# Projecting keys, values and half of the gate from the scaled input, with the shift added afterwards

## The edit

`HT` is first the input times (1 + scale) alone. Keys, values and the u half of the gate are projected from it, and so are the context's keys and values. The shift's chunks are loaded behind u0, u1 and the context; their product with the key/value weights becomes one row for the latent tokens and one for the context, spread over 128 partitions (`CORR`) and added to every key and value tile; their product with u0 and u1 becomes a bias per column (`UB`) of u's gelu. Then the shift is added to the 1,024 own columns of `HT` in place, 11 tiles on VectorE and 5 on ScalarE, and queries and g are projected as before. The 32 attention pairs now begin after four query groups and are put between the halves of 12 query groups, the 16 groups of g and 7 groups of `wo`. Normalization and mixing of g lie within these steps. A fifth weight buffer is added, the dummy matmuls are gone, the rotary tables and the columns of queries and keys are in another order, and the residual rows `X` are loaded after g in the order 0 to 4, 5, 6, 7.

```diff
-ADA = [4, 0, 5, 1, 6, 2, 7, 3, 12, 13, 14, 15, 16, 8, 9, 10, 11, 17, 18, 19, 20, 21, 22, 23]
+ADA = [4, 5, 6, 7, 0, 1, 2, 3] + list(range(8, 24))
...
+EARLY = [("kv", t) for t in range(6, NH)] + [("u", i) for i in range(9)] + [("ada", 0), ("u", 9), ("u", 10), ("u", 11), ("ada", 1), ("u", 12), ("u", 13), ("u", 14),
+         ("ada", 2), ("u", 15), ("ada", 3), ("ctx", 0), ("rows", 0), ("ctx", 1), ("spread", 0), ("spread", 1), ("cols", 0), ("cols", 1)]
+EBANK = {x: 6 + i % 2 for i, x in enumerate(EARLY)}
...
+G_ADA = {0: 12, 3: 13, 4: 14, 7: 15, 10: 16, 13: 17}
+G_BB = {1: 0, 2: 1}
+G_MIX = {5: (0, 0), 6: (0, 1), 8: (1, 0), 9: (1, 1), 11: (2, 0), 12: (2, 1), 14: (3, 0), 15: (3, 1)}
+W_MIX = {0: (4, 0), 1: (4, 1), 2: (5, 0), 3: (5, 1), 4: (6, 0), 5: (6, 1), 6: (7, 0)}
...
@@ SyncE, the residual rows @@
             e.wait_ge(p_g, 2 * NT)
             for t in range(5):
                 e.dma_start(out=X[:, t, :], in_=x_tm[t * 128:(t + 1) * 128, :]).then_inc(d_x[t], 16)
...
@@ GpSimd, loads @@
+            load("u0")
+            e.wait_ge(p_ada, ADA_NO[6])
+            load("u1")
...
+            e.wait_ge(p_ada, ADA_NO[7])
+            load("ada0")
+            e.wait_ge(a_ht, 8)
+            e.wait_ge(v_ht, 8)
+            load("ada1")
+            e.wait_ge(p_ada, ADA_NO[0])
+            load("ada2")
+            e.wait_ge(p_ada, ADA_NO[1])
+            load("ada3")
...
             e.wait_ge(p_ada, ADA_NO[2])
             load("q0")
...
@@ TensorE @@
             for q in range(4):
                 ada_chunk(4 + q, 7)
-                if q < 3:
-                    ada_chunk(q, 7)
-                else:
-                    for i in range(4):
...
-                            run(PS[6], [(HT[0][:, 0:128], HT[j % 4][:, 0:512]) for j in range(8)])
...
+            def u_group(i):
+                b, h, tg = EBANK["u", i], i // 2, i % 2
+                claim(b)
+                run(PS[b], [(wu[:, k, h % 4 * 128:(h % 4 + 1) * 128], HT[k][:, 128 + tg * 512:128 + (tg + 1) * 512]) for k in range(16)]).then_inc(p_u, 1)
+                free[b] = (v_u, i + 1)
...
+            wu = wu0 = weights(e, "u0")
+            for i in range(8):
+                u_group(i)
+            wu = wu1 = weights(e, "u1")
+            u_group(8)
+            ada_chunk(0, EBANK["ada", 0])
+            for i in (9, 10, 11):
+                u_group(i)
+            ada_chunk(1, EBANK["ada", 1])
+            for i in (12, 13, 14):
+                u_group(i)
+            ada_chunk(2, EBANK["ada", 2])
+            u_group(15)
+            ada_chunk(3, EBANK["ada", 3])
...
+            e.wait_ge(v_hs, 11)
+            e.wait_ge(a_hs, 5)
+            wq = weights(e, "q0")
...
@@ ScalarE @@
-                    act(HT[k], XTR[k % 8], AF.Identity, bias=MODCOL[0][:, k, 0:1], scale=MODCOL[1][:, k, 0:1]).then_inc(a_ht, 1)
+                    act(HT[k], XTR[k % 8], AF.Identity, scale=MODCOL[1][:, k, 0:1]).then_inc(a_ht, 1)
...
+                act(HT[k][:, 128:1152], HT[k][:, 128:1152], AF.Identity, bias=MODCOL[0][:, k, 0:1]).then_inc(a_hs, 1)
...
+                act(CAT[:, 8 + h, tg * 512:(tg + 1) * 512], UR[i], AF.Gelu_apprx_tanh, bias=UB[:, h:h + 1]).then_inc(a_ug, 1)
...
+                act(GG[t][:, half * 512:(half + 1) * 512], PS[b], AF.Copy).then_inc(a_gp, 1)
+                if half == 1:
+                    e.wait_ge(a_gp, gi + 1)
+                    act(GG[t], GG[t], AF.Gelu_apprx_tanh).then_inc(a_gg, 1)
...
@@ VectorE @@
+            for k in range(11):
+                e.tensor_scalar(out=HT[k][:, 128:1152], in0=HT[k][:, 128:1152], scalar1=MODCOL[0][:, k, 0:1], scalar2=None, op0=ALU.add).then_inc(v_hs, 1)
...
             def kv_out(t):
...
+                own.up(tt(RA[:, 256:512], src[:, 0:256], CORR[0][:, 0:256], ALU.add))
...
+                rope(RA[:, 256:512], 2, t, out, (v_kr, KT_NO[x]))
+                tt(V[t], src[:, 256:512], CORR[0][:, 256:512], ALU.add).then_inc(v_v, 1)
...
             for gi in range(2 * NT):
+                t, half, k, b = gi // 2, gi % 2, G_STEP + gi, 6 + gi % 2
+                if half == 1 and t >= 1:
                     g_inverse(t - 1)
+                at_first(k, True)
+                if half == 0 and t >= 1:
+                    g_stats(t - 1)
                 if gi in G_ADA:
+                    ada_take(G_ADA[gi], 13 - b)
+                elif gi in G_BB:
+                    g_offset(G_BB[gi], 13 - b)
+                elif gi in G_MIX:
+                    g_mix(*G_MIX[gi], 13 - b)
+                at_second(k)
```

More of the change, by code:

```diff
@@ L56 @@
 SUMS = {t: 1 + [(n, u) for _, n, u in F2[96:]].index((2, t)) for t in range(NT - 1)}
-TURN = [("wo", 0, t) for t in (7, 2, 3, 4)]
+TURN = [("mix", 7, 1), ("wo", 0, 7)]
 for n_ in (1, 2):
@@ L228, in build_program @@
         ONESB = small(BF16, [128])
-        SELB = small(F32, [128])
+        SELB = [small(F32, [128]) for i in range(2)]
+        LB = small(BF16, [16, 32])
+        UB = small(F32, [8])
         LF = small(BF16, [16, 32])
@@ L255, in build_program @@
         d_xt = sems(*["d_xt%d" % i for i in range(8)])
[L256 to L259, removed]
+        d_w = sems(*["d_w%d" % i for i in range(5)])
+        d_ctx = sems("d_ctx0", "d_ctx1")
+        d_rope, = sems("d_rope")
         d_gate = sems(*["d_gate%d" % i for i in range(4)])
@@ L302, in _ @@
             e.wait_ge(a_ht, 8)
-            e.dma_start(out=SELB, in_=selb).then_inc(d_late, 16)
+            for i in range(2):
+                e.dma_start(out=SELB[i], in_=selb[:, i * 128:(i + 1) * 128]).then_inc(d_late, 16)
             e.dma_start(out=LN1GT, in_=ln1_gT).then_inc(d_late, 16)
@@ L320, in _ @@
                 e.dma_start(out=X[:, t, :], in_=x_tm[t * 128:(t + 1) * 128, :]).then_inc(d_x[t], 16)
+            e.wait_ge(p_pv, NP)
+            e.dma_start(out=X[:, 5, :], in_=x_tm[5 * 128:6 * 128, :]).then_inc(d_x[5], 16)
+            e.wait_ge(v_cg, 16)
+            for t in (6, 7):
+                e.dma_start(out=X[:, t, :], in_=x_tm[t * 128:(t + 1) * 128, :]).then_inc(d_x[t], 16)
+            e.wait_ge(v_wox, WO_NO[0, NT - 1])
             e.dma_start(out=LN1G, in_=ln1_g.partition_broadcast(128)).then_inc(d_ln1, 16)
@@ L421, in _ @@
             e.wait_ge(p_ada, ADA_NO[10])
-            load("ada17")
+            load("g0")
             e.wait_ge(p_ada, ADA_NO[11])
+            load("ada12")
+            e.wait_ge(p_q, 16)
+            load("ada13")
+            for n in (14, 15, 16, 17):
+                e.wait_ge(p_ada, ADA_NO[n - 2])
+                load("ada%d" % n)
+            e.wait_ge(p_ada, ADA_NO[16])
             load("o0")
@@ L556, in _ @@
                     for t in range(6):
-                        ins = run(PS[t], [(HT[k][:, t * 128:(t + 1) * 128], wkv[:, k, :]) for k in ks], q == 0, ks[-1] == 15)
+                        ins = run(PS[KVB[t]], [(HT[k][:, t * 128:(t + 1) * 128], wkv[:, k, :]) for k in ks], q == 0, ks[-1] == 15)
                         if ks[-1] == 15:
                             ins.then_inc(p_kv, 1)
-                            free[t] = (v_v, t + 1)
+                            free[KVB[t]] = (v_v, KT_NO["k", t])
                 if q < 3:
@@ L574, in kv_last, with ctx_group @@
                 free[b] = (v_kva, t - 5)
-            def kv_turn(t, b, c0=0):
-                e.wait_ge(v_kr, t + 1)
+            def u_group(i):
[3 more added lines that the diff above has]
+                free[b] = (v_u, i + 1)
+            def ctx_group(t):
+                b = EBANK["ctx", t]
+                claim(b)
+                run(PS[b], [(HCT[k][:, t * 128:(t + 1) * 128], wkv[:, k, :]) for k in range(16)]).then_inc(p_ctx, 1)
+                free[b] = (v_kvc, t + 1)
@@ new lines, in _ @@
+            for t in range(6, NH):
+                kv_last(t)
+            wu = wu0 = weights(e, "u0")
[11 more added lines that the diff above has]
+            u_group(15)
@@ new lines, in _, with u_cols @@
+            ada_chunk(3, EBANK["ada", 3])
+            e.wait_ge(a_hct, 16)
+            ctx_group(0)
+            b = EBANK["rows", 0]
+            e.wait_ge(v_lb, 5)
+            claim(b)
+            for k in range(16):
+                g = k % 4
+                ins = e.matmul(PS[b][32 * g:32 * g + 32, :], lhsT=LB[:, k, :], rhs=wkv[:, k, :], start=(k < 4), stop=(k >= 12), tile_position=(0, 32 * g))
+            ins.then_inc(p_row, 1)
+            free[b] = (a_mt, 1)
+            def u_cols(i, w):
+                b = EBANK["cols", i]
+                claim(b)
+                for k in range(16):
+                    ins = ada_cols(LB, k, w[:, k, :], b)
+                ins.then_inc(p_col, 1)
+                free[b] = (v_ub, 2 * i + 1)
@@ new lines, in kv_spread, with kv_turn @@
+            def kv_spread(i):
+                b = EBANK["spread", i]
+                claim(b)
+                e.matmul(PS[b], lhsT=SELB[i], rhs=MT, start=True, stop=True).then_inc(p_row, 1)
+                free[b] = (a_row, i + 1)
+            ctx_group(1)
+            e.wait_ge(a_mt, 1)
```

(196 more changed lines are left out.)

587 lines of the change are left out of this document (232 added, 355 removed), and 4 rows, old and new, of the table LOADS.

## What the kernel has to compute

```python
def modulate(x, shift, scale):
    return x * (1 + scale) + shift

def adaln(cond, w_ada, b_ada):     # six vectors of 2,048: shift, scale, gate (mixer), shift, scale, gate (MLP)
    m = jax.nn.silu(cond) @ w_ada + b_ada
    return m.reshape(cond.shape[0], N_MOD, D_MODEL)

def chunk_spatial_gate(u, g, ln_g, ln_b, w_s, b_s):
    u = jax.nn.gelu(u)
    g = layer_norm(jax.nn.gelu(g), ln_g, ln_b)
    gc = g.reshape(b, s // CHUNK, CHUNK, GMLP_HEADS, GMLP_HEAD_DIM)
    mixed = jnp.einsum('hpq,bnqhd->bnphd', w_s, gc) + b_s.T[None, None, :, :, None]
    return u * mixed.reshape(b, s, GMLP_WIDTH)

# one layer
k_ctx, v_ctx = context_kv(modulate(ctx, mod_c[:, 0], mod_c[:, 1]), w_in)   # 256 context tokens
h = modulate(x, mod[:, 0], mod[:, 1])
q, k, v, u, g = split_projection(h @ w_in)      # 1024 + 256 + 256 + 1024 + 1024 columns
attn = windowed_attention(axial_rope(q), axial_rope(k), v, k_ctx, v_ctx, sink)
mix = concatenate([attn, chunk_spatial_gate(u, g, ...)]) @ w_out
x = layer_norm(ALPHA * x + mod[:, 2] * mix)
ff = square(relu(modulate(x, mod[:, 3], mod[:, 4]) @ w_ff1)) @ w_ff2
x = layer_norm(ALPHA * x + mod[:, 5] * ff)
```

## The kernel as it stood

| what | value |
|---|---|
| time, median of 3 (lowest to highest) | 1494.64 us (1491.11 to 1546.02) |
| profiled execution, its own time | 1490.18 us |
| its span (slowest core) | 1488.4 us |
| TensorE (PE) busy | 1351.9 us, 91% |
| VectorE (DVE), ScalarE (ACT) busy | 648.4 us, 338.2 us |
| DMA, mean over the span | 121 GB/s |
| first attention pair's reduction starts | 197.5 us |
| last one starts | 386.0 us |
| largest waits of PE from 0 to 560 us | modulation chunks 65.2 us, `w_in` 19.9 us |

### Its profile

One profiled execution on the slowest core, in us unless ns is written; L12 is line 12 of the kernel. 1 busy time (PEld: TensorE's weight loads), 2 busy tenths in 40 slices (PEclk: granted clock), 3 DMA queues, 4 the chain that ended last, 5 costly groups with the idle time before them and its releaser, 6 DMA issues.

```text
span 1488.4 us, 21023 instructions; the slowest of 8 cores (1480.8 to 1488.4 us)
## 1 busy us (share of the span) xinstructions
PE 1351.9 (91%) x8102; PEld 654.3 (44%) x8102; DVE 648.4 (44%) x1155; ACT 338.2 (23%) x587; POOL 54.9 (4%) x101
## 2 busy tenths in 40 slices
PE   0345699999999999999999999999999999999996
PEld 0122355665544445444444444444444444444442
DVE  0011467777676665832343122433222333212677
ACT  0100246666562017311000111000111000111332
POOL 2012000000000000000000000000000000000000
PEclk9966899999999999999999999999999999999998
DMA  9999998577869993499424325325335235239322
GB/s 185 204 203 202 213 166 147 115 136 121 192 120 211 226 173 64 92 164 169 85 57 95 76 57 100 71 57 108 63 63 107 57 65 106 57 71 164 106 85 85
DMA packets 23040, 179.99 MB, mean 121 GB/s; under 512 B 3168, under 2 KB 7520, under 8 KB 12448
## 3 DMA queue, kind: packets, MB, share of 16 engines
q0 software_dynamic: 15824, 155.42, 55.6%
q1 hardware_dynamic: 7120, 23.23, 4.4%
HBM read 311.26 MB, written 8.39 MB: 215 GB/s over the span
## 4 chain that ended last, share of the span: by engine, by line
PE 84%; DMA 8%; DVE 2%; issue 2%; ACT 1%; another core or an unknown queue 1%; POOL 0%; DVEq 0%; ACTq 0%; POOLq 0%
PE ps L491 40%; PE psd L491 38%; DMA regW<-w_in 3%; DMA regW<-w_ada 3%; DMA regW<-w_ff 2%; PE ps L496 2%; PE ps L655 1%; PE ps L501 1%; PE psd L634 1%; DVE regC L1047 0%; PE ps L512 0%; ACT regD L840 0%; DVE regD L1047 0%; PE ps L526 0%
## 5 line engine op out<-in xcount | busy, mean ns | idle before, releaser
L491 PE MATMUL ps<-regC,regW 128*128 128x512 bf16 (+1 forms) x1104 | 244.4, 379 | 1.8 <-DVE regC L1144 1.8
L491 PE MATMUL psd<-regC,regW 128*128 128x512 bf16 x1040 | 230.0, 379 | 2.7 <-DMA regW<-w_ff 2.1
L491 PEld LDWEIGHTS ps<-regC,regW 128*128 128x128 bf16 x1104 | 109.0, 99 | 131.5 <-issue 4.5
L491 PEld LDWEIGHTS psd<-regC,regW 128*128 128x128 bf16 x1040 | 101.4, 98 | 126.4 <-issue 5.0
L840 ACT ACTIVATE regD<-psd 128x512 f32<-128x512 f32 x65 | 38.8, 597 | 509.3 <-PE psd L491 509.3
L1047 DVE TENSOR_TENSOR regW<-regD 128x512 bf16<-128x512 f32 x64 | 44.3, 692 | 180.3 <-ACT regD L840 180.3
L491 PE MATMUL psd<-regW,regB 128*128 128x512 bf16 x512 | 121.0, 379 | 1.6 <-DMA regW<-w_ff 1.6
L491 PE MATMUL psd<-regW 128*128 128x512 bf16 x512 | 121.0, 379 | 0.0
L1047 DVE TENSOR_TENSOR regD<-ps,regD 128x512 f32<-128x512 f32 x82 | 56.5, 690 | 136.0 <-PE ps L491 134.2
L840 ACT ACTIVATE regD<-ps 128x512 f32<-128x512 f32 (+1 forms) x95 | 59.8, 630 | 208.2 <-PE ps L491 197.0
L491 PE MATMUL ps<-regW,regB 128*128 128x512 bf16 x448 | 105.8, 379 | 0.0
(11 more groups left out here) (152 smaller groups left out, 1373.7 us busy)
## 6 DMA issues: line engine op xcount, KB each, us to landing
regW<-w_ff POOLq DMA_DIRECT2D x31, 2048.0 KB, 13.0
regW<-w_ada POOLq DMA_DIRECT2D x23, 2048.0 KB, 22.6
regW<-w_in POOLq DMA_DIRECT2D x7, 2048.0 KB, 17.4
regA<-x_tm SPq DMA_DIRECT2D x8, 1024.0 KB, 25.1
regW<-w_out POOLq DMA_DIRECT2D x4, 2048.0 KB, 18.6
regC<-xT POOLq DMA_DIRECT2D x12, 640.0 KB, 37.3
y<-regA SPq DMA_DIRECT2D x7, 1024.0 KB, 3.9
regB<-xT POOLq DMA_DIRECT2D x4, 640.0 KB, 43.5
```

Source lines behind the costliest of these rows:

```text
L491: ins = e.matmul(out, lhsT=l, rhs=r, start=start and i == 0, stop=stop and i == len(pairs) - 1)
```

## Expected

Data loading bounds the kernel up to 200 us, PE from there: 66 us less behind the first pair, 20 us lost before it, net 46 us, less 5 us, so 1494.6 - 41 = 1453 us, range 1435 to 1478.

## Measured

Slower: a run takes 2.4% more time than it did.

The kernel after took 1529.67 us (median of 4, 1527.21 to 1580.76) beside 1493.49 us for the kernel before on the same chip: ratio 1.0242, 95% interval 1.0215 to 1.0269, slower. The profiled execution took 1530.58 us, its slowest core (core 6) spans 1529.0 us.

A forecast was written before the change was run, and what follows sets the result against it.

The forecast's parts named there:

- work moved into the empty part moves the end: Up to 200 us PE waits for data, then is full; 19 groups moved ahead leave 66 us less behind the first pair.
- the first pair starts at 218 us instead of 197.5 us: Queries start at 198 us; four query groups and VectorE's key corrections take about 20 us before the first attention pair: 20 us lost.
- 5 us cover g's new place beside the attention and the residual rows: Gate's second half, normalization and mixing share steps with attention, and residual rows land just before use: 5 us taken off the gain.
- the 41 us: Whole kernel: predicted gain, net 46 us less 5 us, from 1494.6 to 1453 us.
- its unlikely other side: ScalarE's table changes and VectorE bind 23 attention steps, 1.5 us each, plus 15 us weight loads: about 1500 us; no separate chance.
- the weight loads, pressed together, would cost 15 us: Part of the strongest case for a slower kernel: weight loads pressed together cost 15 us more.

## Afterwards

### Why the prediction was wrong

The prediction was 1453 us, 41 us faster; the kernel took 1529.67 us, 36 us slower.

**The main cause.** Three loads come late: the bias of the mixer's gate (four of 256 KB), the mixing's offset `b_s`, and the residual rows of x. Without them the kernel took 1489.41 us, 40.3 us less and level with the kernel before on the same chip (ratio 0.9994, 0.9983 to 1.0005); without the gate's bias alone it took 1510.28 us, 19.4 us less. (The kernel after was not run beside these two; by the ratios to the kernel before, measured beside each, the gains are about 37 and 15 us.) That is about half of the 77 us between the forecast and the measured time; the other half stands further below. VectorE waited 18.5 us for the bias, 18.3 us for the residual and 5.2 us for `b_s`, in a stretch in which the kernel before waited 8.8 us, for the residual alone. The sizes are not the reason, the time between issue and use is. The bias's memory is that of the last key and value tiles, in both kernels, so its load waits until these are corrected and rotated. In the kernel before the four issues came from 194.25 to 242 us and the first use at 351.72 us; in the kernel after the attention, and with it the first issue, came later (240.07 us), while the gate's chunks moved up between the queries and the first use to 260.96 us. `b_s` got the memory in which keys and queries are corrected and rotated and was issued at 328.38 us, after the last query, instead of at 124.2 us, right behind the first query weights; there it took 67 us to land and nobody waited for it. The first residual rows still lie over the input that g reads, but the output projection now starts with them instead of with a tile whose rows could come earlier.

**That work moved into the empty part moves the end: right.** Sixteen groups of the gate's first half and three query groups, 19 of 3.5 us, were to leave 66 us less behind the first attention pair. The 16 groups did fill the empty part (55.7 us of PE work, where 56 were reckoned). The pairs are spread over as many groups as before, so this shows behind the last pair: from there to the end the span fell from 1103.8 to 1037.6 us, 66.2 us. The agreement to 0.2 us is luck: without the three late loads this part took 1031.5 us, 72.3 us less.

**That the first pair starts at 218 us instead of 197.5 us, 20 us after the first query: half right.** Its scores started at 228.65 us instead of 196.88 us. The 20 us came out as 21 us, but the queries began at 207.7 us, not 198 us. The fourth shift chunk has to wait for the second one's buffer, and PE waited 8.1 us for it.

**That 5 us cover g's new place beside the attention and the residual rows: this is the step that failed.** From the first pair to the last the kernel took 262.8 us instead of 187.7 us, 75.1 us more where the sum had 5. I had looked at the engines' share in the steps of u and at the size of loads, and not at which memory each small load needs and when the new order frees it; the gate's bias and `b_s` were in no term of the sum. The residual was named, as part of 5 us; it and `b_s` together cost 20.9 us.

**Where the 41 us went once the late loads are taken away.** Without them the first pair still starts 30.2 us later than in the kernel before, the part behind the last pair is 72.3 us shorter, and the pairs between take 41.7 us more: 6.7 us up to pair 12, 35.0 us behind it, 7.9 us of these in the single step from pair 12 to 13. A step beside g takes 7.4 us where one beside u took 5.82 us. It is the excess of 1.5 us that the prediction had put, on 23 steps, into its unlikely other side. With about 1.4 us of VectorE work per step left out (statistics over 64 of 512 columns, mixing for one head of four) the steps took 6.67 us and the kernel 1472.31 us, in the one of ten executions with all cores at a mean granted clock of 0.98 (median of all ten 1486.45 us); with gelu and square root as copies besides, so without table changes, 6.23 us and 1462.36 us at the same clock. The table changes alone, with VectorE's work left in, gave 2.5 us. So VectorE is the first limit of these steps and ScalarE the second, and they hide each other. One place is seen where VectorE holds TensorE (PE) back: from 300 to 460 us PE waited 13.7 us for the mixing's scale and offset, which reads the bank that the next group of g wants, and with less VectorE work 3.5 us. No engine is full: in the kernel after, from 400 to 450 us, VectorE is busy 40.61, ScalarE 41.34 and PE 41.66 of 50 us. The Trainium skill, page "ScalarE: Activation LUTs", section "What ACT_TABLE_LOAD costs", gives about 1283 ns for a table load, which the trace of the kernel after shows to the digit (36 loads, mean 1283 ns). It adds a drain of about 1380 ns at every change; the trace does not show that: a load that begins at 391.06 us, right behind the operation before it, is followed by the next activation at 392.36 us.

**That the weight loads, pressed together, would cost 15 us, in the same unlikely case: near that, in two places.** Ahead of the first pair PE waited the 8.1 us for the fourth shift chunk. Behind it PE waited once for a modulation chunk, 3.58 us; with the lower clock after the wait that step took 12.9 us, where steps that hold a chunk took 6.5 to 7.4 us in the kernel before, so about 6 us. The step stays long without the late loads (13.7 us).

What stays open: without the late loads, with less VectorE work and without the table changes the pairs still take 207.0 us against 187.7 us, with 82.7 us instead of 76.3 us for the first twelve steps, in which keys and queries are still rotated; no run took that apart. Nor does a run tell VectorE's amount of work from the time for which the mixing holds its bank. Nor was a kernel run that keeps the three loads and issues them earlier; that they would then cost nothing is not shown, though in the kernel before VectorE waited for neither the bias nor `b_s`.

### What to carry to other kernels

When an order is changed, list for every small load which buffer it lands in, who frees that buffer in the new order, and how many microseconds lie between that and its use; a 256 KB load behind queued weight loads took 21 us here, and PE stood still behind it. When work is moved into steps that another stage shares, add up each engine's time per step for the step in its new form, and see who holds the bank that the next group wants. Here three engines stood at 81% to 83% of such a stretch, none of them full, and the steps were still 1.5 us longer; to relieve ScalarE alone gave 2.5 us, VectorE alone 15 to 17 us, and ScalarE after VectorE another 8 to 10 us.

### What the runs showed of the hardware

A stop of PE costs more than its length: in the kernel after, behind a pause of 9.18 us, seven matmuls took 3.19 us instead of 1.67 us. The granted clock was 0.50 from 262 to 266 us and 1.00 again from 268 us; its mean from 250 to 300 us was 0.86. The Trainium skill's page "TensorE: Matmul & The Clock Gate", section "What's actually happening", says that the clock is throttled by default and that activity releases it, which agrees with this.

What a small load takes depends on what else is under way. In the kernel after the first two of the gate bias's four 256 KB loads took 20.8 and 19.4 us from issue to landing, while weight loads of 2,048 KB were on the other queue (DMA share 1.00 from 241 to 284 us); the last two took 3.9 and 4.5 us: one was issued at 286.29 us, when the last of those weight loads was about to land (289.5 us), the other at 301.18 us, with none under way at that moment. Busy time by stretch, the last two figures DMA share and GB/s:

```profile
241.00:284.00 43.00, 26.73 (x211) 15.61 (x212) 19.09 (x41) 17.19 (x40) 1.06 (x2) 0.88 1.00 159
290.00:300.00 10.00, 8.95 (x72) 5.29 (x71) 7.05 (x17) 6.32 (x15) 0.00 (x0) 1.00 0.00 1
```

The Trainium skill's page "DMA: Bandwidth & Descriptors", section "Rules for kernel authors", says that transfers issued from two engines share the same 16 DMA engines, packet by packet. The trace agrees with that: the same load was some five times as fast once the weight loads were done or nearly so.
